# Gate fetches, scatters, clears and the first pairs of heads put in another order, on one core

## What was changed

Five things change. (1) Of the first four up units SyncE fetches only the first before it asks for the gates of the first 128 tokens; the other three are fetched after. (2) The pacing of the last two of the 16 items of scatters starts at units 122 and 129 and not at 123 and 131. (3) A new semaphore `sc_read` frees the scores' banks as soon as VectorE has read them, instead of after the maximum is found. (4) In the first pair of heads ScalarE copies queries and transposed probabilities ahead of the exponentials, and VectorE normalises the first block and makes l_lo ahead of the split; in the second pair l_lo goes ahead of the second split. (5) The last four clears of layer 0, all released when the attention's 20 units were used, are released at units 22, 23, 24 and 25.

```diff
@@ -40,7 +40,7 @@
 TURN_ORDER = (0, 2, 1, 3, 4, 6, 5, 7)
 FILL = 16
 START_FILL = 30
-PACE_FROM = tuple(range(11, 139, 8))
+PACE_FROM = tuple(range(11, 123, 8)) + (122, 129)
 G_TILES = 4
 RMS_EPS, LN_EPS = 1e-6, 1e-5
 MASKED = -1.0e30
@@ -277,6 +277,7 @@
         v_read = sem("v_read")
         sc_done = sem("sc_done")
         nm_done = sem("nm_done")
+        sc_read = sem("sc_read")
         e_done = sem("e_done")
         p_done = sem("p_done")
         pt_done = sem("pt_done")
@@ -376,11 +377,12 @@
                     sp.dma_start(g_t[c][:, :], gates[layer][bass.ds(i * GROUP + c, 1), :, :].rearrange("o p t -> (o p) t")
                                  ).then_inc(g_landed[c], 16)
 
-                for c in range(GROUP):
-                    up_weights(c, 0)
+                up_weights(0, 0)
                 sp.wait_ge(added[layer][0], 16 * PH * TOPK)
                 for c in range(GROUP):
                     sp.dma_start(g_t[c][:, 0:P], gates[layer][c, :, 0:P]).then_inc(g_landed[c], 16)
+                for c in range(1, GROUP):
+                    up_weights(c, 0)
                 sp.wait_ge(added[layer][1], 16 * PH * TOPK)
                 for c in range(GROUP):
                     sp.dma_start(g_t[c][:, P:T], gates[layer][c, :, P:T]).then_inc(g_second[c], 16)
@@ -477,7 +479,7 @@
                     clear(1, range(8, 32), lambda q: at + SG_V_UNITS + 4 + q)
                 roots()
                 if layer == 0:
-                    clear(0, range(28, NK // ZERO_UNITS), lambda q: ATTN_UNITS)
+                    clear(0, range(28, NK // ZERO_UNITS), lambda q: ATTN_UNITS + q - 26)
                 scatter(layer)
 
                 up = unit0[layer]["up"]
@@ -623,7 +625,15 @@
                         act.wait_ge(pv_done, PAIRS - 2 + 2 * (j - (PAIRS - 2)) + b + 1)
                         act.copy(l_hi[0][:, b * P:b * P + P], pv_last[b]).then_inc(l_hi_done, 1)
 
-                    pair(0)
+                    unit = attention_units(0)[0]
+                    take_turned(0, 0)
+                    split_hi(unit + AHEAD)
+                    take_queries(2, unit)
+                    take_turned(0, 1)
+                    exponentials_of(1, 0)
+                    act.wait_ge(pv_done, 1)
+                    act.copy(l_hi[0][:, :], pv).then_inc(l_hi_done, 1)
+                    exponentials_of(1, 1)
                     pair(1)
                     with act.Fori(0, 2) as i:
                         pair(2, i)
@@ -933,10 +943,11 @@
                             pr = prob[j % 2][b]
                             if not (j < 2 and isinstance(i, int)):
                                 dve.wait_ge(pt_done, i * 4 + (2 * j - 3 + b))
-                            step(dve.scalar_tensor_tensor(
+                            dve.scalar_tensor_tensor(
                                 out=pr, in0=psum[:, 6:8, T * b:T * b + T], scalar=DH ** -0.5,
                                 in1=bias[:, bass.ds(i * 4 + 2 * j, 2), P * (1 - b):P * (1 - b) + T],
-                                op0=ALU.mult, op1=ALU.add))
+                                op0=ALU.mult, op1=ALU.add).then_inc(sc_read, 1)
+                            dve.wait_ge(sc_read, i * 4 + (2 * j + b + 1))
                             step(dve.tensor_reduce(sm[:, b, 0, :], pr, AX.X, ALU.max))
 
                             step(dve.scalar_tensor_tensor(out=sm[:, b, 1, :], in0=sm[:, b, 0, :], scalar=-1.0, in1=own_pair,
@@ -958,11 +969,13 @@
                         scores_of(j + 1, i)
                         split_lo(uq + AHEAD, i)
                         probabilities_of(j + 1, i)
-                        if uw:
+                        if uw and j > 1:
                             split_lo(uw + AHEAD, i)
                         dve.wait_ge(l_hi_done, i * 2 + (j + 1))
                         dve.tensor_tensor(l_lo[0][:, :], pv, l_hi[0][:, :].bitcast(F32), ALU.subtract
                                           ).then_inc(l_lo_done, 1)
+                        if uw and j == 1:
+                            split_lo(uw + AHEAD, i)
 
                     def last_lo(j, b):
                         dve.wait_ge(l_hi_done, PAIRS - 2 + 2 * (j - (PAIRS - 2)) + b + 1)
@@ -975,11 +988,16 @@
                     split_lo(4 + AHEAD)
                     probabilities_of(0, 0, (1,))
                     split_lo(5 + AHEAD)
-                    pair(0)
+                    scores_of(1)
+                    probabilities_of(1, 0, (0,))
+                    dve.wait_ge(l_hi_done, 1)
+                    dve.tensor_tensor(l_lo[0][:, :], pv, l_hi[0][:, :].bitcast(F32), ALU.subtract).then_inc(l_lo_done, 1)
+                    split_lo(attention_units(0)[0] + AHEAD)
+                    probabilities_of(1, 0, (1,))
                     dve.wait_ge(bias_rest, 16)
                     pair(1)
                     with dve.Fori(0, 2) as i:
-                        own.loop(i, 20)
+                        own.loop(i, 16)
                         pair(2, i)
                         pair(3, i)
                         own.end(2)
@@ -1616,7 +1634,7 @@
                     def scores_of(j, i=0):
                         pe.wait_ge(p1_read, i * 2 + (j + 3))
                         if not (j == 0 and isinstance(i, int)):
-                            pe.wait_ge(nm_done, i * 4 + 2 * j)
+                            pe.wait_ge(sc_read, i * 4 + 2 * j)
 
                         for b in range(2):
                             for hd in range(2):
@@ -1688,7 +1706,7 @@
                     last_values(6, 0)
                     turn(6, 1)
                     last_rows(17, 1, PAIRS - 2, False)
-                    pe.wait_ge(nm_done, 2 * PAIRS)
+                    pe.wait_ge(sc_read, 2 * PAIRS)
                     last_values(6, 1)
                     turn(7, 0)
                     pe.wait_ge(lo_done, 19)
```

## The program it belongs to

```python
def windowed_gqa_attention(h, w_in, w_out, sink, rel_table):
    ...
        s = jnp.einsum('bqhgd,bkhd->bhgqk', qb, kb_).astype(jnp.float32) + bias
        s = jnp.where(m, s, -jnp.inf)
        mx = jnp.maximum(jnp.max(s, axis=-1, keepdims=True), sink_f)
        p = jnp.exp(s - mx)
        denom = jnp.sum(p, axis=-1, keepdims=True) + jnp.exp(sink_f - mx)
        p = (p / denom).astype(vb_.dtype)
        return jnp.einsum('bhgqk,bkhd->bqhgd', p, vb_)
...
def peer(h, w_query, sub_keys, expert_down, expert_up):
    ...
    q = (x @ w_query).reshape(T, PEER_HEADS, 2, D_HALF)
    s = jnp.einsum('thcd,hckd->thck', q, sub_keys).astype(jnp.float32)
    s1, i1 = lax.top_k(s[:, :, 0], PEER_TOPK)
    s2, i2 = lax.top_k(s[:, :, 1], PEER_TOPK)
    ...
    gate = jax.nn.softmax(top_s, axis=-1).astype(h.dtype)
    ...
        a = jax.nn.gelu(jnp.einsum('cd,chkd->chk', xc, expert_down[ic]))
        return jnp.einsum('chk,chkd->cd', a * gc, expert_up[ic])
...
def reference(...):
    h = x
    for i in range(DEPTH):
        hn = rms_norm(h, mix_norm_g[i])
        h = h + (windowed_gqa_attention(...) if i % 2 == 0 else chunked_spatial_gating(...))
        h = h + peer(rms_norm(h, ffn_norm_g[i]), ...)
    return rms_norm(h, final_norm_g)
```

## Where the time went without the edit

| | |
|---|---|
| time, median of 3 runs | 1923.99 us (1920.36 to 1925.57) |
| the profiled execution | 1920.0 us, span 1918.1 us |
| PE (TensorE matmul) | 1863.6 us busy, 97% |
| DVE (VectorE) | 1463.2 us, 76% |
| ACT (ScalarE) | 999.8 us, 52% |
| POOL (GpSimd) | 633.7 us, 33% |
| mean DMA rate | 219 GB/s |
| granted TensorE clock | 0.996 |

### Its profile

The page is one execution under the profiler, slowest core; times in us unless marked ns, Lnnn a source line. Parts: engine busy times, 40 slices in busy tenths (PEclk is TensorE's granted clock), DMA queues, the critical chain, the costliest instruction groups (busy, mean ns, idle before and its releaser), DMA issues.

```text
span 1918.1 us, 35656 instructions
## 1 busy us (share of the span) xinstructions
PE 1863.6 (97%) x10544; PEld 1618.5 (84%) x10544; DVE 1463.2 (76%) x3508; ACT 999.8 (52%) x1678; POOL 633.7 (33%) x626
## 2 busy tenths in 40 slices
PE   7999999999999999999999999999999999999998
PEld 7878889997788888888889988888998788888887
DVE  5879889897577676676577789889888577766766
ACT  5655444445455555655444455444445356555564
POOL 1406677777620000000102105676777620000000
PEclk9999999999999999999999999999999999999999
DMA  6985666565678778996859755666566578777775
GB/s 233 352 279 171 177 176 177 165 173 169 171 225 255 240 241 277 292 305 206 295 162 329 277 175 167 176 175 177 163 170 190 162 221 257 243 239 241 242 238 191
DMA packets 159646, 420.65 MB, mean 219 GB/s; under 512 B 32443, under 2 KB 66267, under 8 KB 159036
## 3 DMA queue, kind: packets, MB, share of 16 engines
q1 hardware_dynamic: 130844, 371.32, 63.0%
q0 software_dynamic: 28704, 48.07, 7.5%
HBM read 382.30 MB, written 37.00 MB: 219 GB/s over the span
## 4 chain that ended last, share of the span: by engine, by line
PE 82%; DVE 9%; issue 3%; ACT 2%; another core or an unknown queue 1%; DMA 1%; SPq 0%; POOL 0%; DVEq 0%; POOLq 0%; ACTq 0%
PE psum L1505 18%; PE psum L1507 18%; PE psum L1506 18%; PE psum L1545 17%; PE psum L1549 9%; DVE w_lo L851 3%; ACT w_hi L519 2%; DVE big L1228 1%; PE psum L1767 1%; DVE big L1239 1%; PE psum L1734 1%; DMA raw<-in_query 1%; DVE big L909 0%; DVE w_lo L835 0%
## 5 line engine op out<-in xcount | busy, mean ns | idle before, releaser
L519 ACT CAST w_hi<-raw 128x1024 fp32r<-128x1024 f32 x636 | 669.0, 1052 | 305.9 <-PE psum L1507 287.8
L453 POOL DMA_INDIRECT gates<-whole,address x512 | 558.8, 1091 | 291.3 <-issue 143.5
L1505 PE MATMUL psum<-w_hi,l_hi 128*128 128x512 f32 x1152 | 452.1, 392 | 0.7 <-DVE l_lo L1430 0.5
L1507 PE MATMUL psum<-w_hi,l_lo 128*128 128x512 f32 x1152 | 448.6, 389 | 0.0
L1506 PE MATMUL psum<-w_lo,l_hi 128*128 128x512 f32 x1152 | 448.3, 389 | 0.0
L835 DVE TENSOR_TENSOR w_lo<-raw,w_hi 128x1024 fp32r<-128x1024 f32 x348 | 422.3, 1220 | 30.8 <-ACT w_hi L519 30.7
L1545 PE MATMUL psum<-x_both,w_hi 128*128 128x512 f32 x1600 | 407.7, 396 | 8.3 <-issue 7.9
L1545 PEld LDWEIGHTS psum<-x_both,w_hi 128*128 128x128 f32 x1600 | 288.7, 190 | 64.0 <-issue 10.2
L851 DVE TENSOR_TENSOR w_lo<-raw,w_hi 128x512 fp32r<-128x512 f32 x392 | 266.6, 684 | 47.2 <-issue 25.6
L1505 PE MATMUL psum<-x_both,w_hi 128*128 128x256 f32 x976 | 282.3, 289 | 19.3 <-issue 10.1
L746 ACT COPY big<-psum 128x256 f32<-128x256 f32 x256 | 95.5, 373 | 391.0 <-remote 197.2
(11 more groups left out here) (156 smaller groups left out, 1592.7 us busy)
## 6 DMA issues: line engine op xcount, KB each, us to landing
raw<-in_down SPq DMA_DIRECT2D x256, 512.0 KB
raw<-in_up SPq DMA_DIRECT2D x256, 512.0 KB
raw<-in_sg_units SPq DMA_DIRECT2D x72, 512.0 KB
gates<-zeros POOLq DMA_DIRECT2D x64, 512.0 KB, 7.5
g_t<-gates SPq DMA_DIRECT2D x248, 128.0 KB, 4.2
raw<-in_query SPq DMA_DIRECT2D x32, 512.0 KB
raw<-in_attn_units SPq DMA_DIRECT2D x20, 512.0 KB
gates<-whole,address POOLq DMA_INDIRECT x512
```

The costliest lines, as they stand in the source:

```text
L453: pool.indirect_dma_start(flat, bass.IndirectOffsetOnAxis(address[:, TOPK * m + k:TOPK * m + k + 1], 0), whole[:, t, head, k:k + 1], None, ...
L519: act.copy(w_hi[n % SPLIT][:, :], raw[n % RAW][:, :]).then_inc(hi_done, 1)
L1505: pe.matmul(out_ap, hi_s, hi_m, start=start, stop=False)
L1507: return pe.matmul(out_ap, lo_s, hi_m, start=False, stop=stop)
```

## Expected

TensorE was taken as the bound, busy 1863.6 us of a 1918.1 us span, so only its idle time could be recovered. 1.2 + 0.9 + 1.0 = 3.1 us off 1923.99 gave 1920.9 us, range 1916.5 to 1924.5.

## On the chip

Change in run time: +0.43%.

The changed kernel took 1930.13 us (median of 11 runs, 1926.16 to 1934.05) against 1921.17 us for the kernel before in the same comparison (11 runs, 1919.33 to 1925.57): ratio 1.0043, 95% interval 1.0032 to 1.0054. It is slower by 0.43%, where 0.16% less was forecast.

A forecast was written before the change was run, and what follows sets the result against it.

The forecast's parts named there:

- the closer scatters: GpSimd's gate stores for the last two items: they end earlier and nothing on the path waits for them; no gain counted.
- The strongest way to another outcome: Chained gains exceed visible waits, through starved fetches and VectorE's shorter chain: about 7 us, 1917 us; chance of faster 0.17.
- The first pairs of heads: Attention's first pairs: reordered copies and l_lo recover 1.2 of about 2.3 us of TensorE's waits, as VectorE is nearly full.
- The later clears: Query weight fetch: four 0.5 MB clears delay it, TensorE waits 1.13 us behind it; later clears give back about 0.9 us.
- The early gates: Down to up units: VectorE waits 2.18 us for first gates, TensorE loses about 0.5 us; 1.0 us gained over both layers.
- The sum of these: Whole kernel: first pairs 1.2, clears 0.9 and gates 1.0 us give 3.1 us, 0.16% less time.

## Afterwards

### Why the prediction was wrong

**Main cause.** The change allows the last two of 16 items of GpSimd's indirect gate stores from units 122 and 129 on instead of 123 and 131, and with them TensorE's stream of matmuls stalls for longer, though nothing waits for these stores. That part alone, put into the kernel before, made it 0.61% slower (interval 0.41 to 0.81%); the changed kernel without that part was 0.23% faster than the kernel before (0.09 to 0.37%). With all parts it was 0.43% slower (0.61 less 0.23 is 0.38, the same within the intervals).

**How the pace costs time.** Two stores are allowed for each unit of 2.79 us. At best GpSimd needs 1.27 us from one store to the next (2.53 us for two), but a store takes 1.09 us in the mean with 0.30 us behind it, 2.78 us for two: it has no slack, and falls further behind from item to item (3.5, 4.1 and 5.9 us at the 12th to 14th item of layer 0 in the kernel before). So the earlier pace started nothing earlier (the 16th item at 516.3 us instead of 515.8 us), it only took pauses away. In the changed kernel the 16th item's stores begin 12.7 and 13.1 us after the unit that allows them, against 7.3 and 8.8 us before. While it stores without a pause, far behind its pace, TensorE falls into a stall, which lasts until a pause of GpSimd's: matmuls of one group, with no wait between them, start up to 1.4 us apart, the clock drops from 1.00 to 0.50 3.3 to 5.7 us after the start, and units 129 to 140 (counted from the first query unit of a layer) lost, in both layers together, 23.7 us against their steady pace instead of 12.8 us. The link to the stores was tested from both sides. With the last two items' stores left out, these units lost nothing; with all stores kept, but the two items started at units 124 and 134, they lost nothing either. With the last four items started at units 108, 117, 126 and 135 the losses ahead of them went too, and the kernel took 0.9905 of the kernel before (0.9883 to 0.9926), 1911.81 us against 1929.72 us. Of these 0.95% the four other parts of the change are about 0.23%, so the wider pace is worth about 0.7%.

**The step that failed.** The prediction said that the closer scatters end earlier and nothing on the path waits for them, and gave them a cost of zero. That nothing waited for their result is true. That they end earlier is not: in layer 0 the last store ended at 540.9 us instead of 541.0 us, and in layer 1 at 1557.2 us instead of 1552.3 us, where the units ran 4.1 us later by then at the least. And the cost was not zero but 0.61%: the prediction asked only who waits for the stores, and not what GpSimd's stream does to TensorE while it runs. The sign of this was in the profile before: the stretch from 516 to 520 us had TensorE busy 1.41 of 4 us with 4 matmuls, at a clock of 0.58, while GpSimd went on storing; TensorE's waits from 500 to 560 us were 4.2 us of "issue", the only idle time of that stage and more than the whole forecast gain:

```profile
516.00:520.00 4.00, 1.41 (x4) 0.87 (x4) 1.29 (x2) 0.40 (x1) 2.26 (x2) 0.58 0.24 49
...
PE psum L1545 <- issue: 2.6, 3, 1.2
PE psum L1549 <- issue: 1.6, 2, 1.4
```

These were passed over as idle time with no releaser. An "issue" gap inside a group of matmuls without waits is not harmless bookkeeping: it is a stall whose cause has still to be found. The strongest way to another outcome was also looked for on the wrong side, as a larger gain (about 1917 us).

**The first pairs of heads: right.** 1.2 us were forecast of 2.3 us of visible waits, because VectorE is nearly full there. TensorE's waits in the pairs, from 30 to 100 us, fell from 3.8 us (1.7, 0.7, 0.6, 0.6 and 0.2) to 2.5 us, and the traces show the expected course: the changed kernel has gained 2.0 us by the 9th weight unit of the attention, of which 1.0 us is left at the 13th, and VectorE's idle 0.49 us ahead of the scores is used up.

**The later clears: not shown.** 0.9 us were forecast. ScalarE's 0.92 us wait for the query fetch and TensorE's 1.13 us wait behind it both went, and TensorE's units show 1.0 us gained there. But the kernel before with the new pace alone, its clears untouched, shows 0.9 us gained at the same unit and a wait of 0.2 us instead of 1.13, so the wait differs from trace to trace, and the traces do not show how much of it the clears took. Just ahead, between the attention and the query stage, the clock went to 0.50 for 3.4 us near 108 us, which cost about 0.8 us. This stretch stands in four of the five traces of kernels with these parts of the change (not in the one with the pace of the stores put back to units 123 and 131), and in neither of the two without them. Whether the parts bring it is open.

**The early gates: about the size, in one layer alone.** 1.0 us were forecast for both layers. VectorE's 2.18 us wait for them went, and TensorE's units show 0.9 us gained in layer 1 and 0.0 us in layer 0. In both layers l_lo now waits 0.88 us for ScalarE, and a weight load 0.6 us for w_lo; in layer 0 of the kernel before TensorE had lost nothing but a weight load's 0.48 us. With the pace of the stores put back it was 0.9 us gained in layer 1 and 0.4 us lost in layer 0.

**The sum of these.** 3.1 us were forecast for the parts other than the pace; with the pace put back the changed kernel was 0.23% faster than the kernel before, 4.4 us of 1930 (0.09 to 0.37%, 1.7 to 7.1 us). As a sum that part of the prediction holds, though not each term of it is shown. None of these four parts was tried on its own; their sizes are read from the traces.

**What stays open.** Why stores that come without a pause hold up TensorE's stream of instructions, and what GpSimd itself waits for in the pause of 1.8 to 2.8 us at which the stall ends. The traces show no wait on a semaphore inside the group, no full DMA engines (their share was 0.02 from 516 to 520 us in the changed kernel), and a clock that is still at 1.00 at the start of it. Nor do they settle whether it is the length of the run of stores or their lateness that counts, since the two go together in all kernels tried. The packets of 16 KB on the instruction queue, taken here for the fetches of TensorE's code, came last ahead of the stall of layer 0 at 500.9 us (before) and 501.6 us (changed), each done in 1.3 us or less, and none came during it. The Trainium skill, "Advanced Engine Details and Errata", ISA Cache, gives 16 KB, 256 instructions, for a line of an engine's instruction cache; the profile's row of 55 packets and 0.90 MB on the instruction queue (16.4 KB each) agrees, but no run here shows that the stall is a matter of code.

### What to carry to other kernels

Before an off-path stream of descriptors from GpSimd is packed closer, compare its time per store with the time that its pace allows, and look at TensorE's clock and "issue" gaps in the same stretch: here a schedule that gave two stores 2.79 us, where they took 2.78 us in the mean, had cost 16 us all along, and one that left GpSimd pauses was worth about 0.7% more than the old pace. Stores that nobody waited for were best spread here, not brought forward, up to the point where their landing holds up the next stage (1.3 to 1.4 us in each layer with the widest pace). Idle time in the trace that no releaser explains deserves the first question when the sum of explained waits is as small as 3 us.

### What the runs showed of the hardware

- Long runs of GpSimd's indirect stores of 128 elements without a pause go with stalls of TensorE's instruction stream: 3 to 4 matmuls started in 4 us instead of 24, and up to 12.9 us lost in 12 units; with pauses between the same stores the loss was 0.0 us.
- The second store of the 15th item began 2.9 to 4.9 us after the first in both layers of every kernel that had it, though both are allowed by the same unit. In the kernel before:

```profile
490.74 1.12 POOL L453 DMA_INDIRECT gates<-whole,address  x1 [0.30 <-issue]
495.67 0.96 POOL L453 DMA_INDIRECT gates<-whole,address  x1 [3.81 <-issue]
```

  It is a fixed place in the sequence of stores (the 226th of a layer), and GpSimd starts its last two items with that much more to catch up.
- The granted clock was at 1.00 or at 0.50 in every record; values between are means over a stretch. The Trainium skill, "TensorE: Matmul & The Clock Gate", Part 1, says that the gate which follows TensorE's activity passes 4 or 8 of 8 pulses and nothing between, 1.2 or 2.4 GHz; the traces agree (0.50 from 520 to 524 us in the changed kernel, 1.00 from 528 to 532 us).
